# Attention stage of a two-block transformer kernel: queries' products in pieces of eight blocks, keys' rotation moved to the heads' units

## The chip, the cores and the metric

The kernel runs on one core of a Trainium2 chip. The metric is the device time of one execution, in microseconds (us). Before the change the median of three runs is 827.97 us (826.56 to 829.21). Everything is float32 in value; most matrix products are made of three passes over split operands (below).

## The reference, cut to what matters

Two transformer blocks follow one another on 256 tokens of width 1024. The change lies in the second, whose attention has two halves of eight heads each: a dilated attention (`a`, head width 64) and a dense causal one (`b`, head width 96 = 64 without and 32 with rotary position).

```python
proj = xn @ w_in                      # 1024 -> qa, ka, va (512 each), c_q (768), c_kv (256), k_rope (32)
qa, ka = rms(qa), rms(ka)             # per head; then dilated attention, softmax over keys -> out_a
qb = rms_norm(c_q) @ w_uq             # 768 -> 8 heads x 96
kv = rms_norm(c_kv) @ w_ukv           # 256 -> 8 heads x (64 keys without rotary + 64 values)
kb = concat(k_nope, k_rope for every head)
qb, kb = rms(qb), rms(kb)             # per head, 96 wide
qb, kb = rope on the last 32 of each  # x1*cos - x2*sin, x2*cos + x1*sin
out_b = softmax(causal(qb @ kb.T / sqrt(96))) @ vb
h = h + concat(out_a, out_b) @ w_o    # 1024 x 1024
h = h + relu(rms(h) @ w_ff1)**2 @ w_ff2
```

## The kernel before, in words

Weights stream from memory as units of 128 x 2048 numbers (1 MB). Unit `u` lies in slot `u % 4`. SyncE issues its transfer when unit `u - 4` is used up (`unit_used`, L376). ScalarE rounds it into `whi` (`split_hi`, L498), VectorE subtracts that from the raw weights into `wlo` (`split_lo`, L1004), and only then may TensorE use it (`lo_ready`). `ahead(u)` on both engines splits unit `u + 3`. One block of 128 x 128 weights against 256 tokens is three products (`mm3`, L1773 to L1775): high weights by high and by low activations, low weights by high activations. All engines run orders of instructions that are written out by hand; a wait stands in an engine's own order and holds all that is behind it.

The attention stage is written as pairs of heads `p` = 0 to 7 (0 to 3 of half `a`, 4 to 7 of half `b`). For a pair, TensorE makes the logits (`qk`, L2318 and L2320, into banks 3 and 4), VectorE adds bias or mask and finds the maxima (`logits_row`), ScalarE takes the exponentials (`softmax_exp`, L839), VectorE scales them (`normalise`, L1483 to L1488; of the pairs 3, 4, 5 and 7 the second head is ScalarE's, `normalise_second`), TensorE transposes them (`turn`, L2331, into banks 5 and 6), ScalarE copies them (`probs_copy`, L853), TensorE multiplies by the values (`pv`, L2352 to L2356), and ScalarE and VectorE split the result (`heads_hi`, L858; `heads_lo`, L1492, which signals `head_ml`) as input of the output projection.

Between these steps TensorE does work that the pairs do not need at once. The unit `U_UK` gives the keys of half `b` token by token (L2396 to L2398, banks 1 and 2; ScalarE's `keys_copy` signals `uk_ev`). The three units `U_UQ` give the queries of half `b`: 48 blocks, 12 for each of four head pairs `j`, gathered in bank `(U_UQ + j) % 3`, that is 2, 0, 1, 2. ScalarE takes a pair's queries out with three instructions (`queries_evac(j)`, L892 to L894, which signals `uq_ev`). `queries_stats(j)` (L1863) sums their squares, VectorE's `queries_factor(j)` and GpSimd's `head_factors` make the norm of it, and GpSimd's `rotate(j)` (L473 to L476) rotates them. `keys_turned` (L2384) transposes the normalised keys, and `keys_evac` (L882) copies them out. The four units `U_WO` are the output projection, in parts of 12 products each four blocks wide (`wo_part(n, k, tiles, banks)`), which need the split heads (`head_ml`) and a free bank.

The keys' rotary part is one row set for all heads: ScalarE takes sine and cosine (L825, L827), VectorE rotates (`rotary`, L1636 to L1643), TensorE transposes it (`rope_turned`, L2366), ScalarE copies it (`rope_copy`, which signals `krt`).

In the listing, each engine's order can be followed: TensorE's from `qk(0)` (L2387) on, ScalarE's from `filled(U_VA + 1)` (L897), VectorE's from `logits_row(0)` (L1656).

Of the kernel before, what the change touches and what calls it, by code (L numbers as in the profile page):

```python
# [24 lines left out]
P = 128  # L25
T = 256
# [196 lines left out]
def build_blocks(nc, w, xT, pT, par, cst, lvl, sgw, sgb, lnr, rel, oneh, maskb, pos, out):  # L223
    scratch = nc.dram_tensor("bias_scratch", [HEADS, 512], F32, kind="Internal").ap()
    ctx = ExitStack()
    with ctx:
# [263 lines left out]
        def _(act):  # L490
# [330 lines left out]
            heads_sq(2)  # L821
            ahead(U_KA)
            heads_sq(3)
# [3 lines left out]
            A(cosk[64:96, 0, :], ang[64:96, 0, :], ACT.Sin).then_inc(sem("sin"), 1)  # L827
            ahead(U_KA + 1)
# [157 lines left out]
        def _(dve):  # L986
# [586 lines left out]
            V.tensor_scalar(a_, a_, lim, -lim, ALU.min, ALU.max).then_inc(sem("ang"), 1)  # L1573
            ahead(U_KR)
            scaled_heads(2)
            scaled_heads(3)
            ahead(U_KA)
# [53 lines left out]
            def rotary():  # L1631


                dve.wait_ge(sem("sin"), 2)
                sgn = cst_s[64:96, C_SIGN:C_SIGN + 1]
                link(V.tensor_copy(cosq[64:96, 0, :], cosk[64:96, 0, :]))  # L1636
                link(V.tensor_scalar(sinq[64:96, 0, :], sink[64:96, 0, :], col("qb_swap", 0, 64, 96), sgn, ALU.mult, ALU.mult))
                V.tensor_scalar(sink[64:96, 0, :], sink[64:96, 0, :], col("kb_swap", 0, 64, 96), sgn, ALU.mult, ALU.mult).then_inc(sem("rope"), 1)
                dve.wait_ge(sem("rope"), 1)
                o_ = krope[64:96, 0, :]  # L1640
                link(V.scalar_tensor_tensor(o_, k_, col("kb", 0, 64, 96), cosk[64:96, 0, :], ALU.mult, ALU.mult))
                link(V.tensor_tensor(s_, s_, sink[64:96, 0, :], ALU.mult))
                V.tensor_tensor(kr[96:128, 0, :], o_, s_, ALU.add).then_inc(sem("rope"), 1)  # L1643

# [17 lines left out]
            rotary()  # L1662
            keys_sums()
            normalise(1)
# [15 lines left out]
            dve.wait_ge(sem("maskb_in"), 16)  # L1680
            queries_factor(1)
            logits_row(4)
# [3 lines left out]

            dve.wait_ge(sem("unit_used"), U_WO + 1)
            add_wo(0, 0)
            add_wo(1, 1)
            queries_factor(2)  # L1690
            logits_row(5)
# [4 lines left out]

            queries_factor(3)
            logits_row(6)
            dve.wait_ge(sem("unit_used"), U_WO + 2)
            add_wo(2, 2)  # L1700
            add_wo(3, 0)
# [9 lines left out]
            for m, bank in enumerate((1, 2, 0, 3)):  # L1711
# [55 lines left out]
        def _(pe):  # L1767
# [555 lines left out]
            def turn(p):  # L2323
# [3 lines left out]
                if p == 1:  # L2327
# [74 lines left out]
            qk(1)  # L2402
            turn(0)
            for n in range(3):
                u = U_UQ + n
                arrived(u)
                if n == 0:
                    pe.wait_ge(sem("act_lo"), before("lo", "c") + 4)
                for blk in range(16):
                    i = 16 * n + blk  # L2410
                    h, k = divmod(i, 6)
                    j = h // 2
                    b = (U_UQ + j) % RING
                    if h % 2 == 0 and k == 0:
                        if j < 3 and b:
                            pe.wait_ge(sem("uk_ev"), b)
                        elif j < 3:
                            pe.wait_ge(sem("evac0"), FILLS[U_UK][0])
                        else:
                            pe.wait_ge(sem("uq_ev"), 1)  # L2420
                    if blk == 8:
                        pv(n)
                        if n == 0:
                            rope_turned()
                        if n == 2:
                            keys_turned(0)
                    last = mm3(ps[b][:, (h % 2) * T:(h % 2 + 1) * T], u % SLOTS, blk * P, k, k == 0, k == 5)
                    if k == 5 and h % 2 and blk < 15:
                        last.then_inc(sem("uq_mm"), 1)
                used(last)  # L2430
                if n:
                    queries_stats(n - 1)
                qk(2 + n)
                turn(1 + n)
# [11 lines left out]
            for n in range(2):  # L2446
                banks = ((0, 1), (2, 0))[n]
                if n == 0:
                    pe.wait_ge(sem("uq_ev"), 3)
                else:  # L2450
                    pe.wait_ge(sem("uq_ev"), 4)
                    pe.wait_ge(sem("wo_x"), 1)
                wo_part(n, 0, range(4), banks)
                if n:
                    wo_part(n, 1, range(4), banks)
                pv(3 + n)
                if n == 0:
                    keys_turned(1)
                if n == 0:
                    wo_part(n, 1, range(4), banks)  # L2460
                wo_part(n, 2, range(4), banks)
                used(wo_part(n, 3, range(4), banks))
                queries_stats(2 + n)
                qk(5 + n)
                turn(4 + n)

            pe.wait_ge(sem("wo_x"), 2)
            wo_part(2, 0, (0, 1), (1, 2))
# [3 lines left out]
            wo_part(2, 0, (2, 3), (1, 2))  # L2472
            pe.wait_ge(sem("wo_x"), 4)
            wo_part(3, 0, (0, 1), (0, 3))
            wo_part(2, 1, range(4), (1, 2))
            pe.wait_ge(sem("head_l"), 32)
            wo_part(3, 0, (2, 3), (0, 3))
            wo_part(3, 1, (0, 1), (0, 3))
            turn(6)
            wo_part(3, 1, (2, 3), (0, 3))  # L2480
# [3 lines left out]
            wo_part(2, 2, range(4), (1, 2))  # L2484
            wo_part(3, 2, range(4), (0, 3))
            wo_part(2, 3, (0, 1), (1, 2)).then_inc(sem("wo_bank"), 1)
            used(wo_part(2, 3, (2, 3), (1, 2)))
            wo_part(3, 3, (0, 1), (0, 3)).then_inc(sem("wo_bank"), 1)
            used(wo_part(3, 3, (2, 3), (0, 3)))
# [179 lines left out]
```

## Time and profile before

| | |
|---|---|
| median of three runs | 827.97 us |
| the profiled execution: time, span | 827.33 us, 825.5 us |
| TensorE products (PE), of the span | 813.6 us, 99% |
| weight loads (PEld) | 739.2 us, 90% |
| VectorE (DVE) | 584.4 us, 71% |
| ScalarE (ACT) | 464.6 us, 56% |
| GpSimd (POOL) | 112.1 us, 14% |
| DMA | 143.93 MB, mean 174 GB/s |
| chain that ended last | PE 91%, DVE 4%, ACT 3%, DMA 1% |

The span begins with the first instruction and ends with the last; the 1.8 us between it and the execution's time lie around it. A product is told with its start and its length to the modelled end; since products are pipelined, the distance from start to start tells what one costs. The attention stage that the change touches lies at 552 to 642 us.

### The profile page before, as it was taken

The numbers are of one execution on the slowest core, as the hardware profiler recorded it, in microseconds if no ns is written. First come the engines' busy times: TensorE is split into PE (matmuls) and PEld (weight loads), VectorE is DVE, ScalarE is ACT, GpSimd is POOL, SyncE is SP. The second block draws the span as 40 slices with busy tenths as digits, with TensorE's granted clock in tenths as the row PEclk, the third lists the DMA queues.
The fourth block names the chain that finished last, engine by engine and source line by source line (L and its number), as shares of the span: only waits on it lengthen the run. The fifth ranks groups of instructions, "written<-read, shape, count | busy, mean of one in ns | idle before, by whom it ended". The sixth has DMA issues, their size and how long they took to land.

```text
span 825.5 us, 15302 instructions
## 1 busy us (share of the span) xinstructions
PE 813.6 (99%) x6672; PEld 739.2 (90%) x6672; DVE 584.4 (71%) x745; ACT 464.6 (56%) x596; POOL 112.1 (14%) x76
## 2 busy tenths in 40 slices
PE   9999999999999999999999999998999999999998
PEld 7999988999999998888888799987888888888886
DVE  6968994985966587666666687688866875566653
ACT  6769775654443674544444574456676654444442
POOL 0102780660000000000000000000661000000000
PEclk9999999999999999999999999999999999999999
DMA  8845453443554655556555655554331555555541
GB/s 312 289 156 167 165 181 103 160 158 137 176 166 145 225 184 192 175 194 203 180 186 196 201 180 183 169 196 153 104 103 52 204 204 192 177 193 204 194 163 52
DMA packets 23827, 143.93 MB, mean 174 GB/s; under 512 B 2722, under 2 KB 4786, under 8 KB 7376
## 3 DMA queue, kind: packets, MB, share of 16 engines
q1 hardware_dynamic: 22576, 139.47, 49.4%
q0 software_dynamic: 1040, 3.43, 1.2%
q8 instruction: 53, 0.87, 0.4%
q14 instruction: 14, 0.11, 0.0%
q10 hardware_dynamic: 144, 0.04, 0.0%
HBM read 141.87 MB, written 1.06 MB: 173 GB/s over the span
## 4 chain that ended last, share of the span: by engine, by line
PE 91%; DVE 4%; ACT 3%; DMA 1%; issue 0%; SPq 0%; POOL 0%
PE ps L1773 11%; PE ps L1774 11%; PE ps L1775 11%; PE ps L2155 7%; PE ps L2148 7%; PE ps L2064 6%; PE ps L2062 6%; PE ps L2063 6%; PE ps L2153 4%; PE ps L2150 4%; PE ps L1839 1%; PE ps L1946 1%; PE ps L1842 1%; PE ps L1845 1%; DVE wlo L1004 1%; PE ps L1799 1%
## 5 line engine op out<-in xcount | busy, mean ns | idle before, releaser
L1004 DVE TENSOR_TENSOR wlo<-raw,whi 128x2048 fp32r<-128x2048 f32 x128 | 292.7, 2288 | 74.2 <-ACT whi L498 73.0
L498 ACT ACTIVATE whi<-raw 128x2048 fp32r<-128x2048 f32 x128 | 243.7, 1906 | 128.7 <-DMA raw<-w 128.5
L1773 PE MATMUL ps<-xx,whi 128*128 128x256 f32 x840 | 242.5, 289 | 0.0
L1774 PE MATMUL ps<-xx,whi 128*128 128x256 f32 x840 | 238.1, 283 | 0.0
L1775 PE MATMUL ps<-xx,wlo 128*128 128x256 f32 x840 | 238.0, 283 | 0.0
L1773 PEld LDWEIGHTS ps<-xx,whi 128*128 128x128 f32 x840 | 161.5, 192 | 1.8 <-issue 0.5
L1774 PEld LDWEIGHTS ps<-xx,whi 128*128 128x128 f32 x840 | 161.6, 192 | 0.2
L1775 PEld LDWEIGHTS ps<-xx,wlo 128*128 128x128 f32 x840 | 161.5, 192 | 0.0
L2062 PE MATMUL ps<-whi,xx 128*128 128x512 f32 x216 | 84.1, 390 | 0.0
L2063 PE MATMUL ps<-whi,xx 128*128 128x512 f32 x216 | 84.1, 389 | 0.0
L2064 PE MATMUL ps<-wlo,xx 128*128 128x512 f32 x216 | 84.0, 389 | 0.0
L1346 DVE TENSOR_TENSOR work<-ps,work 128x256 f32<-128x256 f32 x64 | 26.8, 420 | 61.3 <-ACT work L726 61.2
L420 POOL TENSOR_TENSOR work<-work 128x512 f32<-128x512 f32 x28 | 57.8, 2085 | 84.2 <-DVE work L1168 45.4
L2155 PE MATMUL ps<-xx,whi 128*128 128x512 f32 x256 | 64.1, 392 | 0.0
L2148 PE MATMUL ps<-xx,whi 128*128 128x512 f32 x256 | 63.3, 389 | 0.0
L2148 PEld LDWEIGHTS ps<-xx,whi 128*128 128x128 f32 x256 | 47.9, 188 | 10.2 <-issue 0.3
L2155 PEld LDWEIGHTS ps<-xx,whi 128*128 128x128 f32 x256 | 46.0, 189 | 8.2
L730 ACT ACTIVATE xx<-work 128x512 fp32r<-128x512 f32 x27 | 17.1, 633 | 57.6 <-DVE work L1368 27.0
L2064 PEld LDWEIGHTS ps<-wlo,xx 128*128 128x128 f32 x216 | 40.6, 188 | 8.4
L2063 PEld LDWEIGHTS ps<-whi,xx 128*128 128x128 f32 x216 | 40.6, 188 | 8.3
L2062 PEld LDWEIGHTS ps<-whi,xx 128*128 128x128 f32 x216 | 40.6, 188 | 8.3
L726 ACT ACTIVATE work<-ps 128x256 f32<-128x256 f32 x64 | 23.9, 373 | 39.7 <-PE ps L2150 35.4
(295 smaller groups left out, 1125.0 us busy)
## 6 DMA issues: line engine op xcount, KB each, us to landing
raw<-w SPq DMA_DIRECT2D x128, 1024.0 KB, 4.9
raw<-w SPq DMA_DIRECT2D x8, 256.0 KB, 7.6
x<-xT SPq DMA_DIRECT2D x4, 256.0 KB, 5.5
raw<-w SPq DMA_DIRECT2D x2, 512.0 KB, 8.3
work<-bias_scratch POOLq DMA_DIRECT2D x1, 1024.0 KB, 6.9
out<-x SPq DMA_DIRECT2D x3, 256.0 KB, 2.4
work<-lnr POOLq DMA_DIRECT2D x1, 512.0 KB, 6.9
work<-sgw POOLq DMA_DIRECT2D x1, 512.0 KB, 7.6
```

The costliest lines, as they stand in the source:

```text
L420: ins = nc.gpsimd.tensor_tensor(v, v, pair[:, :, 1 - d:2 - d].broadcast_to([P, n, half]), ALU.mult)
L498: A(hi, full, ACT.Copy).then_inc(sem("hi_ready"), 1)
L1004: V.tensor_tensor(lo, full, hi.bitcast(F32), ALU.subtract)\
L1773: mm(out, hi, xh[:, tile, :], start=start, stop=False, skip_group_check=skip)
L1774: mm(out, hi, xl[:, tile, :], start=False, stop=False, skip_group_check=skip)
L1775: return mm(out, wlo[:, slot, at:at + width], xh[:, tile, :], start=False, stop=stop, skip_group_check=skip)
L2062: mm(o, xh[:, base + kk, xs], whi[:, slot, wc], start=first, stop=False, skip_group_check=True)
L2063: mm(o, xl[:, base + kk, xs], whi[:, slot, wc], start=False, stop=False, skip_group_check=True)
L2064: return mm(o, xh[:, base + kk, xs], wlo[:, slot, wc], start=False, stop=end, skip_group_check=True)
L2148: mm(o[:, :], whi[:, u % SLOTS, w(k)], xx[:, base + k, :, :], start=k == 0, stop=False)
L2150: last = mm(o[:, 0:T], wlo[:, u % SLOTS, w(k)], xh[:, base + k, :], start=False, stop=k == 7)
L2155: last = mm(o[:, :], whi[:, u % SLOTS, w(k)], xx[:, base + k, :, :], start=False, stop=k == 7, skip_group_check=True)
```

## The change

On TensorE, `rope_turned` moves up behind the keys' unit. The queries' 48 blocks are no longer done unit by unit (16 at a time, with `pv` in the middle) but in six pieces of eight, one ahead of each `qk` and each `pv` of the first three pairs. The queries' banks become `j % 3` (0, 1, 2, 0). The parts of the output projection are spread in smaller pieces: two of them go ahead of `qk(4)`, where none went before. `queries_stats(j)` goes behind the `turn` instead of ahead of the `qk`. The banks of the output projection are renamed to fit.

On ScalarE, sine and cosine go ahead of `heads_sq(2)`; `softmax_exp(0)` goes ahead of `keys_copy(0)`; `rope_copy` and `ahead(U_UK)` go ahead of `softmax_exp(1)`. From the second pair on ScalarE's order is the old one. On VectorE, `rotary` goes up behind `scaled_heads(3)`, the splits of units go one place up, `keys_norm` goes ahead of `normalise(2)`, and `queries_factor` goes behind the `logits_row` of its pair. No instruction is added or dropped.

```diff
--- before.py
+++ after.py
             ahead(U_KR)
-            heads_sq(2)
-            ahead(U_KA)
-            heads_sq(3)
             act.wait_ge(sem("ang"), 1)
             A(sink[64:96, 0, :], red[64:96, 0, :], ACT.Sin).then_inc(sem("sin"), 1)
             act.wait_ge(sem("ang"), 2)
             A(cosk[64:96, 0, :], ang[64:96, 0, :], ACT.Sin).then_inc(sem("sin"), 1)
+            heads_sq(2)
+            ahead(U_KA)
+            heads_sq(3)
...
-                b = (U_UQ + j) % RING
+                b = j % 3
...
             ahead(U_VA + 1)
+            softmax_exp(0)
             keys_copy(0)
-            softmax_exp(0)
             keys_copy(1)
+            rope_copy()
 
             probs_copy(0)
+            ahead(U_UK)
             softmax_exp(1)
             heads_hi(0)
-            rope_copy()
-            ahead(U_UK)
             queries_evac(0)
...
             scaled_heads(2)
             scaled_heads(3)
+            rotary()
             ahead(U_KA)
...
             logits_row(1)
-            rotary()
             keys_sums()
+            ahead(U_UK)
             normalise(1)
             heads_lo(0)
             keys_factor()
 
             logits_row(2)
-            ahead(U_UK)
+            keys_norm()
             normalise(2)
             heads_lo(1)
-            keys_norm()
-
+
+            logits_row(3)
             queries_factor(0)
-            logits_row(3)
...
-            qk(1)
-            turn(0)
...
+            rope_turned()
+            def queries(first, end):
+                for i in range(first, end):
...
+                    if i == 0:
+                        pe.wait_ge(sem("evac0"), FILLS[U_UK][0])
+                    elif i % 12 == 0 and j < 3:
+                        pe.wait_ge(sem("uk_ev"), j)
+                    elif i % 12 == 0:
+                        pe.wait_ge(sem("uq_ev"), 1)
...
+            queries(0, 8)
+            qk(1)
+            turn(0)
+            queries(8, 16)
+            pv(0)
+            queries(16, 24)
+            qk(2)
+            turn(1)
+            queries(24, 32)
+            pv(1)
+            queries(32, 40)
+            qk(3)
+            turn(2)
+            queries_stats(0)
+            queries(40, 48)
+            pv(2)
+            keys_turned(0)
+            pe.wait_ge(sem("uq_ev"), 3)
+            wo_part(0, 0, range(4), (1, 2))
+            wo_part(0, 1, range(4), (1, 2))
+            qk(4)
+            turn(3)
+            queries_stats(1)
+            wo_part(0, 2, range(4), (1, 2))
+            pv(3)
+            keys_turned(1)
+            pe.wait_ge(sem("uq_ev"), 4)
+            wo_part(1, 0, (0, 1), (0, 1))
+            wo_part(1, 1, (0, 1), (0, 1))
+            qk(5)
+            turn(4)
+            queries_stats(2)
+            used(wo_part(0, 3, range(4), (1, 2)))
+            wo_part(1, 2, (0, 1), (0, 1))
+            pv(4)
+            wo_part(1, 3, (0, 1), (0, 1))
+            pe.wait_ge(sem("wo_x"), 1)
+            for k in range(3):
+                wo_part(1, k, (2, 3), (0, 1))
+            used(wo_part(1, 3, (2, 3), (0, 1)))
+            qk(6)
+            turn(5)
+            queries_stats(3)
...
```

TensorE's order behind the keys' unit, before: the second pair's logits (L2318, L2320) and the first pair's transposes (L2331) stand ahead of the first block of queries.

```order
L2318 MATMUL ps<-work 128x128 [waits head_l]
L2318 MATMUL ps<-work 128x128
L2320 MATMUL ps<-work 128x256 x2
L2331 MATMUL ps<-cst_s,work 128x128 [waits head_p]
L2331 MATMUL ps<-cst_s,work 128x128 x5
L1773 MATMUL ps<-xx,whi 128x256 [waits uk_ev,act_lo,lo_ready]
```

The same place after the change begins so; 21 more products of the same three lines (L1773 to L1775) follow:

```order
L2366 MATMUL ps<-cst_s,work 128x64 [waits rope]
L2366 MATMUL ps<-cst_s,work 128x64
L1773 MATMUL ps<-xx,whi 128x256 [waits evac0,act_lo,lo_ready]
L1774 MATMUL ps<-xx,whi 128x256
L1775 MATMUL ps<-xx,wlo 128x256
```

And behind these 24 products stands:

```order
L2318 MATMUL ps<-work 128x128 [waits head_l]
L2318 MATMUL ps<-work 128x128
L2320 MATMUL ps<-work 128x256 x2
L2331 MATMUL ps<-cst_s,work 128x128 [waits krt,head_p]
L2331 MATMUL ps<-cst_s,work 128x128 x5
```

So 24 products of queries and the keys' rotary transpose moved ahead of `qk(1)` and `turn(0)`.

TensorE's order around the first product that waits for the third pair's queries to be out of their bank (`uq_ev`), before: it stands behind the fourth pair's `turn`. Between `keys_turned(0)` (L2384) and these rows stand 24 products of queries.

```order
L1863 MATMUL ps<-cst_s,work 32x1 [waits head_ml,uq_ev]
L1863 MATMUL ps<-cst_s,work 32x1 x15
L2318 MATMUL ps<-work 128x128 [waits q_rot,kb_n,head_l]
L2318 MATMUL ps<-work 128x128
L2320 MATMUL ps<-work 128x256 x2
L2331 MATMUL ps<-cst_s,work 128x128 [waits head_trc,head_p]
L2331 MATMUL ps<-cst_s,work 128x128 x5
L1773 MATMUL ps<-xx,whi 128x256 [waits head_ml,lo_ready,uq_ev]
```

After the change it stands directly behind `pv(2)` and `keys_turned(0)`:

```order
L2352 MATMUL ps<-work 64x128 [waits sq_eps,head_ml,head_trc]
L2352 MATMUL ps<-work 64x128
L2354 MATMUL ps<-work 64x128 x2
L2356 MATMUL ps<-work 64x128 x2
L2384 MATMUL ps<-cst_s,work 96x128 [waits head_l,k_n]
L2384 MATMUL ps<-cst_s,work 96x128 x7
L1773 MATMUL ps<-xx,whi 128x256 [waits head_ml,lo_ready,uq_ev]
```

Nothing stands between the transposes of the keys and the waiting product any more.

ScalarE's order at the same place is one and the same in both kernels. L858 is `heads_hi(2)`, L882 `keys_evac(0)` and `(1)`, L847 and L848 `normalise_second(3)`, L498 the split of the unit `U_WO + 1`, and the first L892 to L894 are `queries_evac(2)`, the second `queries_evac(3)`.

```order
L858 ACTIVATE xx<-ps 128x256 [waits head_pv]
L882 ACTIVATE work<-ps,gkb 96x512 [waits kt_mm] x2
L847 ACTIVATE work<-work 128x128 [waits head_rec]
L848 ACTIVATE work<-work 128x256
L498 ACTIVATE whi<-raw 128x2048 [waits raw_in0]
L892 ACTIVATE work<-ps 32x512 [waits uq_mm]
L893 ACTIVATE work<-ps 96x512
L894 ACTIVATE work<-ps,par_s 96x512
L892 ACTIVATE work<-ps 32x512 [waits unit_used]
```

Nothing moved here.

## Rows read from the trace of the kernel before

**Rows 1.** Longest wait of TensorE in the whole span: total us, times, longest.

```profile
PE ps L2331 <- DVE work L1488: 2.5, 1, 2.5
```

**Rows 2.** Timeline of TensorE at turn(0): start, length, [idle before, releaser].

```profile
573.01 1.44 PE L2331 MATMUL ps<-cst_s,work 128*128 128x128 f32 x6 [2.46 <-DVE work L1488]
574.09 0.56 PE L1773 MATMUL ps<-xx,whi 128*128 128x256 f32 x1
...
578.24 0.44 PE L2352 MATMUL ps<-work 128*64 128x128 f32 x4
```

**Rows 3.** Stretches at 573 to 577: length, TensorE busy (products), granted clock, DMA.

```profile
573.20:573.40 0.20, 0.20 (x3) 0.50 0.87 369
...
576.60:576.80 0.20, 0.20 (x3) 1.00 0.00 0
```

**Rows 4.** Timeline of TensorE, prices of its steps, 579 to 604.

```profile
579.31 0.39 PE L1773 MATMUL ps<-xx,whi 128*128 128x256 f32 x1
...
582.38 0.49 PE L2318 MATMUL ps<-work 64*128 64x128 f32 x4
...
591.71 0.43 PE L1863 MATMUL ps<-cst_s,work 96*32 96x1 f32 x32 [0.86 <-DVE xx L1492]
...
597.41 1.08 PE L2384 MATMUL ps<-cst_s,work 128*96 128x128 f32 x8
598.25 0.36 PE L1773 MATMUL ps<-xx,whi 128*128 128x256 f32 x1
...
601.65 0.71 PE L2318 MATMUL ps<-work 96*128 96x128 f32 x4
...
603.07 0.82 PE L2331 MATMUL ps<-cst_s,work 128*128 128x128 f32 x6
603.69 0.38 PE L1773 MATMUL ps<-xx,whi 128*128 128x256 f32 x1
```

**Rows 5.** Timeline of ScalarE from keys_evac(0) to queries_evac(3).

```profile
598.10 1.26 ACT L882 ACTIVATE work<-ps,gkb 96x512 f32<-96x512 f32 x2
599.25 0.39 ACT L847 ACTIVATE work<-work 128x128 f32<-128x128 f32 x1
...
599.94 1.90 ACT L498 ACTIVATE whi<-raw 128x2048 fp32r<-128x2048 f32 x1
601.87 0.59 ACT L892 ACTIVATE work<-ps 32x512 f32<-32x512 f32 x1
...
603.66 0.59 ACT L892 ACTIVATE work<-ps 32x512 f32<-32x512 f32 x1
```

**Rows 6.** Timeline of TensorE at pv(3) and pv(5).

```profile
606.24 0.44 PE L2352 MATMUL ps<-work 128*64 128x128 f32 x4 [0.86 <-ACT work L853]
...
625.19 0.44 PE L2352 MATMUL ps<-work 128*64 128x128 f32 x4 [0.25 <-ACT work L853]
...
626.00 0.71 PE L2318 MATMUL ps<-work 96*128 96x128 f32 x4
```

**Rows 7.** Timeline of ScalarE at probs_copy(5).

```profile
624.27 0.87 ACT L853 ACTIVATE work<-ps 128x384 f32<-128x384 f32 x2 [0.91 <-PE ps L2331]
```

**Rows 8.** Timeline of VectorE at the split of the unit U_VA+1.

```profile
554.40 2.29 DVE L1004 TENSOR_TENSOR wlo<-raw,whi 128x2048 fp32r<-128x2048 f32 x1 [1.90 <-ACT whi L498]
```

**Rows 9.** Stretch of rotary on VectorE: length, busy (instructions).

```profile
575.53:578.14 2.61, 2.40 (x6) 0.80 0.00 0
```

**Rows 10.** Timeline of VectorE and GpSimd at 605: a split beside a rotation.

```profile
605.01 2.28 DVE L1004 TENSOR_TENSOR wlo<-raw,whi 128x2048 fp32r<-128x2048 f32 x1
605.03 3.39 POOL L474 TENSOR_TENSOR work<-work 32x512 f32<-32x512 f32 x1
```

**Rows 11.** Timeline of TensorE in the first stage.

```profile
12.06 0.70 PE L1890 MATMUL ps<-whi,xx 128*128 128x512 f32 x2 [0.90 <-ACT whi L547]
...
18.50 0.62 PE L1897 MATMUL ps<-wlo,xx 128*128 128x512 f32 x2
```

**Rows 12.** Page, costliest groups: 128x512 products: busy us, mean ns.

```profile
L2155 PE MATMUL ps<-xx,whi 128*128 128x512 f32 x256 | 64.1, 392 | 0.0
```

More of the change, by code:

```diff
@@ L1629, in keys_norm @@
                 ins.then_inc(sem("k_n"), 1)
[L1631 to L1643, printed above, removed]
             def queries_factor(j):
@@ L1680, in _ @@
             dve.wait_ge(sem("maskb_in"), 16)
+            logits_row(4)
             queries_factor(1)
-            logits_row(4)
             ahead(U_UQ + 1)
@@ L1685, in _ @@
             heads_lo(3)
+            logits_row(5)
+            queries_factor(2)
             dve.wait_ge(sem("unit_used"), U_WO + 1)
[L1688 to L1691, printed above, removed]
+            add_wo(0, 1)
+            add_wo(1, 2)
             ahead(U_UQ + 2)
@@ L1695, in _ @@
             ahead(U_WO)
+            logits_row(6)
             queries_factor(3)
-            logits_row(6)
             dve.wait_ge(sem("unit_used"), U_WO + 2)
-            add_wo(2, 2)
-            add_wo(3, 0)
+            add_wo(2, 0)
+            add_wo(3, 1)
             heads_lo(5)
@@ L1710, in _ @@
             dve.wait_ge(sem("wo_x"), 4)
-            for m, bank in enumerate((1, 2, 0, 3)):
+            for m, bank in enumerate((2, 0, 1, 3)):
                 if m % 2 == 0:
@@ L2326, in turn @@
                     pe.wait_ge(sem("head_trc"), 2 * p)
-                if p == 1:
+                if p == 0:
                     pe.wait_ge(sem("krt"), 1)
@@ L2401, in _ @@
             used(last)
-            qk(1)
-            turn(0)
[L2404 to L2410, printed above, removed]
-                    h, k = divmod(i, 6)
[L2412 to L2428, printed above, removed]
-                        last.then_inc(sem("uq_mm"), 1)
[L2430 to L2434, printed above, removed]
@@ new lines, in _ @@
+            rope_turned()
+            def queries(first, end):
+                for i in range(first, end):
+                    n, blk = divmod(i, 16)
+                    h, k = divmod(i, 6)
+                    j, u = h // 2, U_UQ + n
+                    if blk == 0:
+                        arrived(u)
+                    if i == 0:
+                        pe.wait_ge(sem("act_lo"), before("lo", "c") + 4)
+                    if i == 0:
+                        pe.wait_ge(sem("evac0"), FILLS[U_UK][0])
[3 more added lines that the diff above has]
+                        pe.wait_ge(sem("uq_ev"), 1)
+                    last = mm3(ps[j % 3][:, (h % 2) * T:(h % 2 + 1) * T], u % SLOTS, blk * P, k, k == 0, k == 5)
+                    if i % 12 == 11 and j < 3:
+                        last.then_inc(sem("uq_mm"), 1)
+                    if blk == 15:
+                        used(last)
@@ L2444, in wo_part @@
                 return last
[L2446 to L2465, printed above, removed]
+            queries(0, 8)
[41 more added lines that the diff above has]
+            queries_stats(3)
             pe.wait_ge(sem("wo_x"), 2)
-            wo_part(2, 0, (0, 1), (1, 2))
+            wo_part(2, 0, (0, 1), (2, 0))
             pv(5)
@@ L2471, in _ @@
             pe.wait_ge(sem("wo_x"), 3)
-            wo_part(2, 0, (2, 3), (1, 2))
+            wo_part(2, 0, (2, 3), (2, 0))
             pe.wait_ge(sem("wo_x"), 4)
-            wo_part(3, 0, (0, 1), (0, 3))
-            wo_part(2, 1, range(4), (1, 2))
+            wo_part(3, 0, (0, 1), (1, 3))
+            wo_part(2, 1, range(4), (2, 0))
             pe.wait_ge(sem("head_l"), 32)
-            wo_part(3, 0, (2, 3), (0, 3))
-            wo_part(3, 1, (0, 1), (0, 3))
+            wo_part(3, 0, (2, 3), (1, 3))
+            wo_part(3, 1, (0, 1), (1, 3))
             turn(6)
-            wo_part(3, 1, (2, 3), (0, 3))
+            wo_part(3, 1, (2, 3), (1, 3))
             turn(7)
@@ L2483, in _ @@
             pv(7)
[L2484 to L2489, printed above, removed]
+            wo_part(2, 2, range(4), (2, 0))
+            wo_part(3, 2, range(4), (1, 3))
+            wo_part(2, 3, (0, 1), (2, 0)).then_inc(sem("wo_bank"), 1)
+            used(wo_part(2, 3, (2, 3), (2, 0)))
+            wo_part(3, 3, (0, 1), (1, 3)).then_inc(sem("wo_bank"), 1)
+            used(wo_part(3, 3, (2, 3), (1, 3)))
             pe.wait_ge(sem("head_trc"), 16)
```

11 lines of the change are left out of this document (added).

## The prediction

> **What bounds the kernel now.** I read the page's busy shares first: TensorE's products fill 99% of the span and it is 91% of the chain that ended last. Time can be won here only where TensorE waits or runs slowly. So the waits come second. The longest of the whole span is 2.46 us, at L2331, for VectorE's L1488 [rows 1, 2]. That is `turn(0)`, waiting for the first pair's scaled exponentials, because nothing but `qk(1)` stands between the keys' unit and it. Third comes the timeline there. The product behind the six transposes starts 1.08 us after them, and the 24 products from 574.09 to 578.24 take 4.15 us [rows 2], though the same 24 take 3.07 us from 579.31 to 582.38 [rows 4]. The granted clock says why: 0.50 of full speed (1.2 GHz) at 573.20 to 573.40, and 1.00 (2.4 GHz) again at 576.60 [rows 3]; TensorE had stood idle before it fell. Six transposes normally cost 603.69 - 603.07 = 0.62 us [rows 4], so the wait has a second price of (1.08 - 0.62) + (4.15 - 3.07) = 1.5 us. Fourth come the smaller waits of the stage: 0.86 us at `queries_stats(0)` for VectorE's `heads_lo(1)` [rows 4], 0.86 us at `pv(3)` and 0.25 us at `pv(5)` for ScalarE's copies of the transposes [rows 6].
>
> **Prices on TensorE, start to start.** A piece of eight blocks, 3.07 us. A `qk` of half `b`, 603.07 - 601.65 = 1.42 us. A `turn`, 0.62 us. `keys_turned`, 598.25 - 597.41 = 0.84 us, and its last product ends 1.08 us after its start [all rows 4]. A `pv`, 626.00 - 625.19 = 0.81 us [rows 6]. `queries_stats` lasts 0.43 us to its modelled end [rows 4], as start to start between 0.3 and 0.43; I take 0.36. No work is added or dropped, so only waits and clock change.
>
> **The queries ahead of `qk(1)`.** 24 products (3.07 us) and the keys' rotary transpose (579.31 - 578.24 - 0.81 = 0.26 us [rows 2, 4, 6]) now stand ahead of `turn(0)`: 3.33 us against a wait of 2.46. ScalarE takes the first exponentials ahead of the keys' copy, so they are no later than before. The wait goes and with it the slow clock: -2.46 - 1.50. What is late next is `qk(1)`, 3.3 us later, and with it the second pair, which reaches `turn(1)` behind two more pieces of eight; I find more than 1 us of room there. `queries_stats(0)` stood ahead of `qk(3)` and now stands behind `turn(2)`, a `qk` and a `turn` further on, so it finds `heads_lo(1)` done: -0.86. Together **-4.82 us** up to `pv(2)`. `keys_turned(0)` would have started at 597.41; one more piece is done ahead of it, so it starts at 597.41 + 3.07 - 4.82 = 595.66.
>
> **The new wait.** The first product of the output projection goes into banks 1 and 2, so it waits for `queries_evac(2)`. Before, 24 products, `queries_stats(1)`, `qk(4)` and `turn(3)` stood between `keys_turned(0)` and it: 603.69 - 598.25 = 5.44 us. Now nothing does. ScalarE's order at that place has not changed: it needs the end of `keys_turned(0)` for `keys_evac(1)` (half of 599.25 - 598.10, 0.57), then scales the fourth pair (599.94 - 599.25 = 0.69), splits the unit `U_WO + 1` (601.87 - 599.94 = 1.93) and takes out the third pair's queries (603.66 - 601.87 = 1.79) [rows 5]. That is 4.98 us behind the end of `keys_turned(0)`, whose last product ends 0.24 us after TensorE could go on. So TensorE waits **+5.2 us**, from 596.5 to 601.7, whatever VectorE does. Behind the waiting product stand `qk(4)` and all later pairs, so ScalarE and VectorE go idle with it.
>
> **The clock behind it.** A wait of 2.46 us was followed by the fall above; the waits of 0.86 us were not. 5.2 us lies beyond the first, so I expect the fall. I price it like the row: **+1.5 us**. From below it is 0 (no fall). From above I take the first stage: after a wait of 0.90 us at 12.06 the 128x512 products still last 0.62 us at 18.50 [rows 11], against a mean of 0.39 [rows 12]. That is half rate for 6.9 us, a loss of 3.45 us. By the spacing of products, not the clock column, which has no entry that early.
>
> **The stage behind.** Here TensorE is -4.82 + 5.2 + 1.5 = 1.9 us late. In its own order from 601.7: 24 products with the clock's price (4.57), `qk(4)`, `turn(3)`, `queries_stats(1)` (2.40), to 608.7; 12 products (1.54), `pv(3)`, `keys_turned(1)`, to 611.9. `pv(3)` does not wait, since ScalarE took out all queries while TensorE stood and the copy is ready: -0.86. I leave 0.1 for the split of `U_WO + 1`, which VectorE starts behind `logits_row(4)`, just in time. Late by 1.1 us. Then 12 products, `qk(5)`, `turn(4)`, `queries_stats(2)` and the 12 of `wo_part(0, 3)`, to 617.5.
> At `pv(5)` ScalarE comes last again. VectorE adds the output projection's first banks only at 617.5. That is two instructions of 512 columns; a split of 2048 takes 2.28 us [rows 10], so half of it, 1.14, is near and 0 and 2.28 are the bounds; I take 1.2. A split of 2.28 and a reciprocal follow, to 621.2, then ScalarE's part of the scaling (0.69), two splits (3.86) [rows 5] and the copy (0.87) [rows 7]: 626.6, where `pv(5)` started at 625.19. Late by 1.45 us, +0.35. The unit split there (`U_WO + 3`) also holds VectorE's logits of pair 6, so `qk(7)` waits about 0.4 us more (0 to 1): near 627.9 against 626.00 [rows 6]. The last pairs' chain of exponentials, scaling and copies keeps this, and I add 0.1. Sum: -4.82 + 5.2 + 1.5 - 0.76 + 0.35 + 0.4 + 0.1 = **+2.0 us**. The last three together are 0.85, with 0 and 2 as bounds.
>
> **What I cost at nothing.** `rotary` on VectorE, 2.61 us [rows 9], moves into an idle stretch of 1.90 us ahead of the split of the unit `U_VA + 1` [rows 8]. The split comes 0.7 us later, at 557.4, and TensorE needs it near 559.3, half way through the values' unit. Without that cover it would cost 0.7. Sine and cosine move into ScalarE's wait for the keys' unit.
> GpSimd's rotations move against VectorE's splits. One of the three instructions lasts 3.39 us beside a split of 2.28 [rows 10]. The fourth pair's rotation is the one that counts. It starts behind `queries_factor(2)`, near 618, and ends between 621.4 (one such instruction) and 628.2 (three); I take the middle, 624.8, ahead of `qk(7)` at 627.9. In the Trainium skill, "SBUF — State Buffer" (the part on the shared port pair) says that VectorE's instructions with two SBUF inputs and GpSimd's exclude each other for the whole instruction, one being blocked. The trace agrees with its 3.39 us. By this rule each of the three could be blocked in turn, which as an estimate makes `qk(7)` 0.3 us later and the sum 2.3.
>
> **The forecast.** Against the profiled execution: 827.33 + 2.0 = 829.3 us. The runs' median lies 0.64 us above that execution, which gives 830.0. I take 829.7. A difference from 827.97 of up to 0.3% (2.5 us) is what a measurement of this kernel cannot tell from none: 825.5 to 830.5.
>
> **The rivals.**
> *The clock stays low for as long as in the first stage.* For it: the wait is twice as long as the one that was followed by the fall, and the first stage shows half rate for 6.9 us of products. Against it: the recovery at 576.60 came 3.6 us after the restart. It costs 1.95 us more: 831.3 to 831.6, slower. It decides from about 4.5 us of half rate.
> *The clock does not fall, or the end swallows the loss.* For it: the later chain runs on ScalarE, not TensorE. Without 1.5 us: +0.5, 828.2.
> *The new wait does not appear*, because ScalarE has the third pair's queries out in time. Then the gain stays: -4.82 - 0.76 = -5.6, 822.1, faster. For it: `uq_mm` of that pair is signalled at block 36, early. Against it: ScalarE's own order, unchanged, puts `queries_evac(2)` behind `keys_evac(1)`, which needs the transposes directly ahead of the wait.
> *Later waits grow by more*, since the order behind `turn(3)` holds VectorE's additions behind `wo_part(0, 3)`: the upper bound of 2 in place of 0.85, 831.0, slower.
>
> **How the numbers follow.** Forecast 0.47, of which 0.10 falls above 830.5 (its own range is 828.3 to 831.0). Long slow clock 0.27 (0.25 slower, 0.02 same). No fall or swallowed 0.13 (0.12 same, 0.01 faster). No new wait 0.05, faster. Larger later waits 0.08, slower. So faster 0.06, same 0.51, slower 0.43. The range leaves out the case without the new wait and the ends of the clock's cases: 827.4 to 832.3.
>
> **What would show it.** `turn(0)` without a wait, and the granted clock at 1.00 through 573 to 577. A wait of 5.0 to 5.4 us ahead of the first L1773 behind L2384 near 596.5, released by ScalarE's L894. The granted clock at 0.50 after it, for about 3 us. No wait at `pv(3)`, one of 0.3 to 0.6 us at `pv(5)`. The prediction is wrong if that wait is under 4 us, or if the clock stays at 1.00 behind it.

## The result, and the profile after

The changed kernel takes 834.17 us in the median of four runs (832.79 to 835.06), against 827.56 us (826.56 to 829.21) for the kernel before on the same chip. The ratio is 1.0077 [1.0058, 1.0096]: slower, by 6.6 us. The forecast was 829.7 us and no difference that can be measured; the range ended at 832.3. Run again later (`r1_after_again` below) the same kernel gave 832.77 us and 1.0063 [1.0047, 1.0079], 4.8 us behind the kernel before. So the change is slower beyond doubt, by 4.8 to 6.6 us.

The profiled execution of the changed kernel took 834.61 us with a span of 831.6 us. TensorE's products are busy for 815.3 us of it, 98%:

```profile
PE 815.3 (98%) x6672; PEld 739.5 (89%) x6672; DVE 583.9 (70%) x745; ACT 465.2 (56%) x596; POOL 110.9 (13%) x76
...
PE   9999999999999999999999999999798999999998
...
0.00:567.15 567.15, 562.87 (x5010) 1.00 0.53 183
567.15:648.61 81.46, 73.09 (x703) 0.96 0.28 93
648.61:831.60 182.99, 179.34 (x960) 1.00 0.52 178
...
573.00:577.00 4.00, 3.92 (x35) 1.00 0.52 217
603.80:604.80 1.00, 1.00 (x5) 0.50 0.00 0
608.60:609.00 0.40, 0.40 (x3) 0.50 0.00 0
609.40:610.00 0.60, 0.60 (x5) 0.70 0.00 0
```

Above are the page's busy line and its row of TensorE in 40 slices, then windows of TensorE (from:to, length, busy time, products, granted clock, DMA share, GB/s). I cut both spans at the same two instructions, the first product of `qk(0)` and the first of the second feed-forward unit. The stage between them lasts 81.46 us; before, it goes from 565.82 to 642.52:

```profile
565.82:642.52 76.70, 71.48 (x704) 0.98 0.29 98
```

So 4.76 us of the 6.1 us between the spans lie in the stage, 0.01 behind it, and 1.33 ahead of it. Ahead of `qk(0)` TensorE's program is the old one, and over the twelve profiles of this study `qk(0)` starts anywhere between 564.86 (`e2_evac2_early`) and 567.15. I take those 1.33 us for chance and not for the change (see what stays open, below). The windows from 573 on answer to [rows 3]: where the clock had been at 0.50, it is at 1.00; it is at 0.50 (1.2 GHz) 30 us later instead, for 6.1 us, from the restart at 603.73 to about 609.8.

The waits of TensorE in the changed kernel (line, releaser, us in total, times, longest), and the timeline at those that the prediction speaks of:

```profile
PE ps L1773 <- ACT work L894: 5.2, 1, 5.2
PE ps L2352 <- DVE nt L1451: 2.0, 1, 2.0
...
PE ps L2148 <- DVE work L1368: 1.1, 1, 1.1
...
PE ps L2331 <- DVE work L1488: 0.3, 1, 0.3
...
575.29 0.73 PE L2331 MATMUL ps<-cst_s,work 128*128 128x128 f32 x5
...
597.46 1.08 PE L2384 MATMUL ps<-cst_s,work 128*96 128x128 f32 x8
...
603.73 0.58 PE L1773 MATMUL ps<-xx,whi 128*128 128x256 f32 x1 [5.19 <-ACT work L894]
...
609.02 0.63 PE L2318 MATMUL ps<-work 96*128 96x128 f32 x2
...
631.27 0.44 PE L2352 MATMUL ps<-work 128*64 128x128 f32 x4 [2.03 <-DVE nt L1451]
```

The reader is to see three things. The wait of 2.46 us at `turn(0)` [rows 1, 2] is gone: 575.29 has no bracket. The new wait of 5.19 us stands where it was foreseen, behind `keys_turned(0)`, for the last instruction of `queries_evac(2)`. And `pv(5)` waits 2.03 us, where it waited 0.25 [rows 6], with another releaser: no longer ScalarE's copy, but L1451, VectorE's `queries_factor(3)`.

**The balance of the stage.** Gone: 2.46 and its slow clock 1.50, 0.86 at `queries_stats(0)`, 0.86 at `pv(3)`, 0.25 at `pv(5)`; together 5.93. New: 5.19, 2.03, 0.28 at `turn(2)`, and 2.70 of clock (from `e7_fill22` below). That is 10.20, and 10.20 - 5.93 = 4.27. The other 0.49 of 4.76 is what is left by difference: starts of the new order's smaller pieces, none of which I can name.

### The profile page after: what moved, and what is told of

It reads as the page before. It is cut to its first block, busy times and chain, and to the rows that moved or that the text cites. A ratio compares the mean times of both kernels' runs of the same rounds, so it can differ in the third digit from the quotient of the medians.

```text
span 831.6 us, 15303 instructions
## 1 busy us (share of the span) xinstructions
PE 815.3 (98%) x6672; PEld 739.5 (89%) x6672; DVE 583.9 (70%) x745; ACT 465.2 (56%) x596; POOL 110.9 (13%) x76
## 4 chain that ended last, share of the span: by engine, by line
PE 47%; DVE 4%; ACT 2%; issue 1%; POOL 0%
PE ps L2155 5%; PE ps L2148 5%; PE ps L2064 5%; PE ps L2062 5%; PE ps L2063 5%; PE ps L1773 3%; PE ps L1774 3%; PE ps L1775 3%; PE ps L2153 3%; PE ps L2150 3%; DVE wlo L1004 1%; ACT whi L498 1%; PE ps L1799 1%; PE ps L1804 1%; PE ps L1800 1%
## 5 line engine op out<-in xcount | busy, mean ns | idle before, releaser
L498 ACT ACTIVATE whi<-raw 128x2048 fp32r<-128x2048 f32 x128 | 243.7, 1905 | 128.2 <-DMA raw<-w 128.2
L1773 PE MATMUL ps<-xx,whi 128*128 128x256 f32 x840 | 243.3, 290 | 5.2 <-ACT work L894 5.2
L1775 PE MATMUL ps<-xx,wlo 128*128 128x256 f32 x840 | 238.6, 284 | 0.0
L1773 PEld LDWEIGHTS ps<-xx,whi 128*128 128x128 f32 x840 | 161.9, 193 | 7.4 <-ACT work L894 5.4
L1775 PEld LDWEIGHTS ps<-xx,wlo 128*128 128x128 f32 x840 | 162.0, 193 | 0.0
L2148 PE MATMUL ps<-xx,whi 128*128 128x512 f32 x256 | 63.4, 390 | 1.1 <-DVE work L1368 1.1
L2148 PEld LDWEIGHTS ps<-xx,whi 128*128 128x128 f32 x256 | 47.8, 188 | 11.5 <-issue 1.5
```

The source lines that it names most:

```text
L498: A(hi, full, ACT.Copy).then_inc(sem("hi_ready"), 1)
L1773: mm(out, hi, xh[:, tile, :], start=start, stop=False, skip_group_check=skip)
L1775: return mm(out, wlo[:, slot, at:at + width], xh[:, tile, :], start=False, stop=stop, skip_group_check=skip)
L2148: mm(o[:, :], whi[:, u % SLOTS, w(k)], xx[:, base + k, :, :], start=k == 0, stop=False)
```

## The experiments

Lengths of the stage are taken as above; before 76.70 us, after 81.46 us. The ratio to the kernel before stands with each.

### Whose wait is it at `pv(5)`: `e1_factor3_first`

```diff
-            logits_row(6)
             queries_factor(3)
+            logits_row(6)
```

> The changed kernel with one step of VectorE's order put back: queries_factor(3) ahead of logits_row(6). In the changed kernel's trace pv(5) waits 2.03 us for queries_factor(3), because VectorE does it behind logits_row(6). Theory (this wait sets the end of the stage): pv(5) waits only for ScalarE's copy again, 0.2 to 0.5 us, and the time falls by 1.5 to 2.0 us against the changed kernel, to about 832.4 us. Rival (ScalarE's and VectorE's chain of pair 6 is what counts, and the wait at pv(5) only stands in front of it): qk(7) or turn(6) waits instead and the time falls by less than 0.5 us.

Measured: 830.98 us (829.09 to 832.14), ratio 1.0040 [1.0026, 1.0053]; stage 78.98. TensorE's waits:

```profile
PE ps L1773 <- ACT work L894: 5.2, 1, 5.2
PE ps L2352 <- ACT work L853: 0.7, 2, 0.6
...
PE ps L2318 <- DVE work L1470: 0.3, 1, 0.3
```

One moved call takes the 2.03 us away. What is left there is 0.57 us for ScalarE's copy at `pv(5)` and 0.32 us at `qk(7)`: what the prediction had priced (+0.35 and +0.4; here +0.32 and +0.32). So both the theory and its rival hold in part: the wait for `queries_factor(3)` goes, and a smaller one appears at `qk(7)`. The median falls by 3.2 us against 834.17 and by 1.8 against the later 832.77, where 1.5 to 2.0 were expected; the profiled execution, 829.09 us, is the fastest of the five. `pv(5)` writes bank 7, from which `queries_factor(3)` reads the sums, so it waits for `sq_eps` 4. In the changed kernel VectorE comes to it last of all:

```profile
627.22 2.29 DVE L1004 TENSOR_TENSOR wlo<-raw,whi 128x2048 fp32r<-128x2048 f32 x1 [0.93 <-ACT whi L498]
629.42 0.34 DVE L1470 CUSTOM_DVE_ANT_0 work<-ps,work,nt 128x128 f32<-128x128 f32 x1
...
630.97 0.16 DVE L1451 TENSOR_SCALAR nt<-ps 128x4 f32<-128x4 f32 x1
```

That is the changed kernel's VectorE: the split of `U_WO + 3` (which itself waits for ScalarE's), the logits of pair 6, and only then an instruction of 0.16 us that could have run since `queries_stats(3)`. The split stood ahead of this instruction before the change too; what the change put ahead of it is the logits, 1.55 us from 629.42 to 630.97. Of the stage's 2.48 us, 1.46 - 0.32 = 1.14 come from these waits. Most of the rest is the clock: behind the same wait of 5.19 us the 24 products took 4.25 us here (601.90 to 606.15) and 5.29 us in the changed kernel (603.73 to 609.02). The clock was at 0.50 for 2.9 us behind the restart here, against 6.1:

```profile
602.00:605.00 3.00, 3.00 (x15) 0.53 0.00 0
...
605.40:605.80 0.40, 0.40 (x6) 1.00 0.00 0
```

### Is ScalarE's order the cause of the 5.19 us: `e2_evac2_early`

```diff
-                queries_evac(i - 1)
+                if i == 2:
+                    queries_evac(1)
+                    queries_evac(2)
```

> The changed kernel with one step of ScalarE's order moved: queries_evac(2) directly behind queries_evac(1), so ahead of probs_copy(2), the keys' copies and the split of the unit U_WO + 1. Theory (the wait of 5.19 us at the first product of the projection and the slow clock behind it, 2.5 us, make the change slower): both vanish, -7.2 to -7.7 us against the changed kernel, to about 826.7 us, granted clock 1.00 through 603 to 610. Rival (the rest of the stage is bound by ScalarE and VectorE, so that TensorE only waits later): new waits of 3 us and more at qk(4), turn(3) or pv(3), and a gain of under 4 us.

Measured: 825.41 us over 11 runs, ratio 0.9967 [0.9954, 0.9980], stage 74.92. The wait is gone and no other takes its place; `pv(5)` keeps 2.05 us. TensorE's largest wait in the stage (its lines are two further down than in the changed kernel), and the clock behind it:

```profile
PE ps L2354 <- DVE nt L1453: 2.1, 1, 2.1
...
621.50:623.00 1.50, 1.50 (x10) 0.59 0.00 0
623.00:625.00 2.00, 2.00 (x8) 0.50 0.00 0
```

With the wait and its clock, 5.19 + 2.70 = 7.9 us could have gone; the stage is 6.54 shorter. The rest is a low clock in this profile that the changed kernel's lacks: behind the 2.05 us TensorE goes on at 620.85, and from about 621.8 to 625.1 the clock is at 0.50 (the 0.59 is a mean over the fall), where it stays at 1.00 behind the 2.03 us of the changed kernel. So the expected 1.00 held where the old wait had been, and not behind `pv(5)`. The third pair's queries are complete half way through the piece behind `pv(1)`, near 589.7, and ScalarE begins to take them out at 601.9 in the changed kernel; only their place in its order made TensorE stand.

### Both: `e3_both`

> Both steps of the two runs before, queries_evac(2) early and queries_factor(3) ahead of logits_row(6). Theory (two separate waits on TensorE's path): the gains add, about -9.3 us against the changed kernel, to 824.9 us, 2.7 us below the kernel before. Rival (one chain behind both): not more than the larger of the two alone, 826.7 us.

Both edits together: 824.14 us (821.95 to 824.91), ratio 0.9949 [0.9934, 0.9963], stage 72.22. TensorE's largest waits in the stage (the lines are two further down than in the changed kernel):

```profile
PE ps L2354 <- ACT work L853: 0.7, 2, 0.6
...
PE ps L2320 <- DVE work L1472: 0.3, 1, 0.3
```

The page gives TensorE 99%. The gains add: the stage is 9.24 us shorter than the changed kernel's, and the two edits alone gave 2.48 and 6.54. Both edits keep the order on TensorE as the change made it. So the rest of the change was worth 76.70 - 72.22 = 4.5 us in these profiles (by the medians, 827.65 and 824.14, 3.5 us; the profiled execution is the fastest of the five). Two orders on the other engines, ScalarE's that was left as it was and VectorE's that was moved, turned it into a loss of 4.8.

### What does the low clock cost: `e5_fill` and `e7_fill22`

Both add products of an identity by itself, whose result nothing reads, between `keys_turned(0)` and the wait, so that TensorE does not stand idle: 44 and 22 of them.

```diff
             keys_turned(0)
+            idle_products(6, 22)
             pe.wait_ge(sem("uq_ev"), 3)
```

> The changed kernel with 44 products of the identity into a free bank between keys_turned(0) and the wait for the queries' copy; nothing else changes. They fill the wait without shortening it. Theory (2.5 us of the loss are the clock that falls in the 5.2 us of idleness): granted clock 1.00 through 603 to 610, the 24 products behind the wait take 3.1 us and not 5.3, and the time falls by 1.5 to 2.5 us, to about 832 us. Rival (the slow stretch lies beside waits that would come anyway): the clock stays up but the time falls by less than 0.5 us, since pv(5) waits for longer.

Measured: 836.40 us, ratio 1.0099 [1.0082, 1.0115], stage 83.14. The filler was too long: a product of it costs 0.22 us and not half of that, so the 44 last 9.75 us (597.67 to 607.42) and themselves push the stage. The clock stayed at full speed and the 24 products behind took 2.95 us, but the time does not tell what the clock costs. Hence the second:

> The changed kernel with 22 products of the identity between keys_turned(0) and the wait for the queries' copy. The run with 44 showed that one takes 0.22 us at full clock, so that 44 (9.7 us) overran the wait; 22 fill 4.8 of its 5.2 us. Theory (the clock that falls in the idleness is a loss of its own, on top of the wait): a wait of 0.3 to 0.6 us is left, the clock stays at 1.00, the 24 products behind take 3.1 us and not 5.3, and the time falls by 2 to 2.5 us against 834.2, to about 832 us. Rival (the loss by the clock is swallowed at pv(5)): pv(5) waits 4 us instead of 2.0 and the time stays within 0.5 us.

Measured: 831.85 us over 6 runs, ratio 1.0051 [1.0034, 1.0068], stage 78.76.

```profile
602.11 0.39 PE L1773 MATMUL ps<-xx,whi 128*128 128x256 f32 x1 [0.28 <-ACT work L894]
...
605.07 0.50 PE L2318 MATMUL ps<-work 96*128 96x128 f32 x3
...
602.20:605.00 2.80, 2.80 (x24) 1.00 0.00 0
```

This is the cleanest comparison of the study. The first product of the projection starts 36.57 and 36.58 us behind `qk(0)` in the two kernels, so the release itself comes at the same moment; the long wait behind it is the same (2.05 us and 2.03 us at `pv(5)`); and the 24 products take 2.96 us instead of 5.29. The stage is 2.70 us shorter: that is the price of the low clock in this profile. The prediction had 1.5. The medians of the runs are nearer to each other, 831.85 against 834.17 and 832.77, so over many executions the price is rather 1 to 2.3 us, and against the later set it can't be told from nothing: the intervals [1.0034, 1.0068] and [1.0047, 1.0079] overlap. The profiled execution is the fastest of its six (829.09 us) and the only one whose mean granted clock over the span is 1.000. The other five have 0.995 to 0.998, which points to a low stretch in them too; no profile shows where.

### Undo one move of TensorE: `e4_qk4_first`

`qk(4)`, `turn(3)` and `queries_stats(1)` go back between `keys_turned(0)` and the wait.

```diff
             keys_turned(0)
+            qk(4)
+            turn(3)
+            queries_stats(1)
             pe.wait_ge(sem("uq_ev"), 3)
             wo_part(0, 0, range(4), (1, 2))
             wo_part(0, 1, range(4), (1, 2))
-            qk(4)
-            turn(3)
-            queries_stats(1)
```

> The changed kernel with one step of TensorE's order put back: qk(4), turn(3) and queries_stats(1) stand again between keys_turned(0) and the projection's first parts; ScalarE and VectorE as in the changed kernel. Theory (the parts of the projection were moved ahead of steps that had covered ScalarE's 5 us): the wait at L1773 falls from 5.19 us by the 2.4 us of these steps less their own waits, to 2 to 3 us, and the time by 2.5 to 4 us against the changed kernel's 834.2, to 830 to 832 us. Rival (the pieces of eight and the new banks cost the time, not the place of the projection's parts): within 1 us of 834.2 us.

Measured: 829.85 us over 11 runs, ratio 1.0025 [1.0013, 1.0036], stage 79.29.

```profile
PE ps L2352 <- DVE nt L1451: 2.0, 1, 2.0
PE ps L1773 <- ACT work L894: 1.7, 1, 1.7
PE ps L2318 <- issue: 1.0, 1, 1.0
```

The 5.19 us shrink to 0.96 + 1.66, not to nothing. `qk(4)` now needs the keys that ScalarE has just begun to copy: the profile names no releaser, but `keys_evac` runs from 596.75 to 598.01 and `qk(4)` starts at 598.10. So the old cover gains 2.2 us of the stage in this profile, and moving ScalarE's three instructions 6.5. The clock behind the 1.66 us:

```profile
602.40:606.00 3.60, 3.60 (x23) 0.71 0.00 0
606.00:607.50 1.50, 1.50 (x9) 0.56 0.00 0
```

Both are means over windows in which the clock changes: it stays at 1.00 for 1.6 us behind the restart at 602.34 and is at 0.50 for the 3.4 us after that. A second stretch at 0.50 lasts 3.4 us from 627.8, behind the wait of 2.02 us at `pv(5)`; the changed kernel has none there. So the 2.2 us say too little: by the ratios of the runs (1.0025 against 1.0063 and 1.0077) the old cover gives back 3.1 to 4.3 us.

### One part of the change alone: `e6_rotation_alone`

The kernel before with only sine, cosine and `rotary` at their new places.

> The kernel before with only the keys' rotation moved: sine and cosine ahead of heads_sq(2) on ScalarE, rotary behind scaled_heads(3) on VectorE. TensorE's order as before. Theory (the rotation is covered at both places, and turn(0)'s wait has nothing to do with it): the first part of the stage up to turn(0) within 0.2 us of before, VectorE 2.6 us freer ahead of normalise(1), and the time within 1 us of 827.6 us; the wait of 0.86 us at queries_stats(0) shrinks. Rival (the 0.7 us later split of U_VA + 1, or the table of sines loaded early, holds TensorE): a new wait near 559 us and +0.7 us or more.

Measured: 826.77 us over 11 runs, ratio 0.9986 [0.9977, 0.9996], stage 74.84. VectorE takes the split of `U_VA + 1` at 555.47, and TensorE does not wait for it. So the move costs nothing, as priced. Of the 1.86 us less in the stage, 0.33 are a shorter wait at `queries_stats(0)` (0.53 for 0.86). The other 1.5 are not the rotation's: `turn(0)` waits the same 2.46 us, but here no low clock follows it:

```profile
PE ps L2331 <- DVE work L1488: 2.5, 1, 2.5
...
573.00:577.00 4.00, 3.63 (x30) 1.00 0.33 139
```

Against [rows 3]: the same wait, at the same distance from `qk(0)`, once followed by 0.50 and once by 1.00. The other executions bear this out: the mean granted clock over the span is 1.000 in four of the eleven of this kernel, and 0.997 to 0.999 in all 49 executions of the kernel before that ran beside the experiments.

### Two further steps: `e8_copy5_early` and `e9_norm2_first`

`e3_both` still waits 0.57 us at `pv(5)` for ScalarE's copy, and 0.27 us at `turn(2)`. The first of these kernels puts `probs_copy(5)` ahead of `ahead(U_WO + 1)` on ScalarE:

```diff
-            ahead(U_WO + 1)
             probs_copy(5)
+            ahead(U_WO + 1)
```

> The kernel of run e3_both (both waits mended) with probs_copy(5) ahead of the split of U_F2 on ScalarE, instead of behind it. In e3_both pv(5) waits 0.57 us for this copy and qk(7) 0.32 us for VectorE's logits of pair 6. Theory (the two splits ahead of the copy hold pv(5)): the wait at pv(5) goes, -0.5 us against e3_both, to about 823.6 us. Rival (VectorE's logits of pair 6 set the end of this stretch): qk(7) waits 0.8 us instead and the time is the same as e3_both's 824.1 us.

Measured: 822.87 us, ratio 0.9940 [0.9924, 0.9956], stage 72.21. The stage is that of `e3_both` to 0.01 us: the wait of `pv(5)` goes from the copy to VectorE (0.49 us, L1453, two lines down from L1451). The rival was right that VectorE takes over, but not on the place: `qk(7)` waits 0.38 us, not 0.8. The intervals of the ratios of this kernel and of `e3_both` overlap. The second, from `e3_both` too, undoes one move of the change on VectorE:

```diff
-            keys_norm()
             normalise(2)
             heads_lo(1)
+            keys_norm()
```

> The kernel of run e3_both with keys_norm back behind heads_lo(1), as before the change, so that normalise(2) no longer waits for it. Theory (keys_norm, 1.9 us and GpSimd's factor ahead of it, is what turn(2) waits 0.27 us for): the wait at turn(2) goes, -0.3 us, to about 823.8 us. Rival (heads_lo(1) or another step becomes late, or keys_turned(0) now waits for keys_norm): no gain.

Measured: 822.62 us (821.96 to 823.43), ratio 0.9941 [0.9927, 0.9954], stage 71.89. The wait of `turn(2)`, 0.27 us, is gone, and the stage is 0.33 us shorter than that of `e3_both`. It is the shortest stage of the study, though the runs can't tell this kernel from `e8_copy5_early` (0.9941 and 0.9940): it keeps the change's order on TensorE, and is 5.4 us faster than the kernel before in runs on the same chip.

### The changed kernel again: `r1_after_again`

> The changed kernel once more, unaltered, for a second profile of it. Its first profile holds 1.33 us more than before's ahead of qk(0), where the code is the same, with one wait of 1.13 us at 383 us behind a late transfer of weights. Theory (that wait is chance): it is absent or elsewhere, qk(0) starts between 564.8 and 566.5 us as in the other profiles, and the stretch from qk(0) to the first product of U_F2 is 81 to 82 us again (78.9 to 80.5 if the half rate behind the wait lasts only 3.3 us). Rival (the new program delays its own first half): qk(0) at 567 us or later.

Measured: 832.77 us (831.61 to 834.73), ratio 1.0063 [1.0047, 1.0079], stage 81.49 against 81.46, the same waits (0.27, 5.19, 2.05), and the clock still at 0.50 at 608 to 609. So the stage is reproduced to 0.03 us, while the medians of the two sets of runs lie 1.4 us apart. `qk(0)` starts at 566.58, 0.08 above what the theory allowed and below the rival's 567. The wait at L2148 is there again, with 0.5 us for 1.1.

## Why the prediction was wrong, point by point

The way was right and the size was wrong by more than the range allowed: +2.0 us was forecast for the stage, a difference too small to be told from none, and 4.76 measured.

| term | predicted | measured |
|---|---|---|
| gain up to `keys_turned(0)` | -4.82 | -4.35 |
| wait for `queries_evac(2)` | +5.2 | +5.19 |
| clock behind it | +1.5 | +2.70 |
| `pv(3)` | -0.76 | -0.86 |
| `pv(5)` | +0.35 | +1.78 |
| `qk(7)` | +0.4 | 0 |
| the last pairs | +0.1 | 0.0 |
| left by difference | | +0.3 |
| sum | +2.0 | +4.76 |

**The step that failed is "At `pv(5)` ScalarE comes last again".** It followed ScalarE's chain to the copy and stopped there. `pv(5)` waits for three semaphores, and the change had moved the sender of one, `queries_factor(3)`, behind `logits_row(6)`, 1.55 us of VectorE's time behind a split that had stood ahead of it before too. The prediction had followed `queries_factor(2)` to GpSimd's rotation, but not asked who waits for `queries_factor(3)`. The wait grew by 2.03 - 0.25 = 1.78 us against 0.35; `qk(7)` then waits for nothing more, so the last three terms together are 1.78 against 0.85. `e1_factor3_first` shows it: with that one call back, the terms are +0.32 and +0.32, which is what the step had worked out for ScalarE and for VectorE's logits; the moved call itself cost 2.03 - 0.57 - 0.32 = 1.14 us. The rival "later waits grow by more" had a size near this (the bound of 2 for the last three terms), but gave another cause and 0.08 of the chance.

**The clock's term was mis-sized: 1.5 predicted, 2.70 measured** in this profile (`e7_fill22`). It took the price from the wait of 2.46 us, though the wait here is twice as long, and then gave the larger bound (3.45, from [rows 11, 12]) a rival's place. By the prediction's own point of decision, 4.5 us of half rate, that rival is the nearer: half rate lasts 6.1 us in both profiles of the changed kernel. That it came near is luck, for its source was misread. The 0.62 us of [rows 11] are the length of two products (x2), from the start of the first to the end of the second. One by one, the 30 products from 12.06 to 18.95 last 0.39 us in the mean, as in [rows 12], and start every 0.23 us: full rate. The first stage shows no slow stretch behind its wait of 0.90 us, so no row stood behind the 6.9 us of half rate and the bound of 3.45. What the runs showed in its place is 6.1 us of half rate and a price of 2.70.

**How the misses add up.** Between +2.0 and +4.76 lie 1.20 us of the clock, 0.93 of the last three terms, 0.47 of the gain (next point) and the 0.3 left over, less 0.10 at `pv(3)`. With the first two alone the forecast would have been 831.8 us, still within the range; with all of them 832.5, just outside. The 834.17 of the first set hold 1.8 us more that are not in the stage.

**The gain was 0.47 smaller.** `keys_turned(0)` starts 30.31 us behind `qk(0)` with 24 more products ahead of it than before, where it started at 31.59: 31.59 + 3.07 - 30.31 = 4.35. Of the missing 0.47, 0.28 is a wait at `turn(2)` for `normalise(2)`, which the change puts behind `keys_norm`; the prediction had not looked at that exchange. `e9_norm2_first` takes it away. The remaining 0.2 I can't place.

**What held.** `turn(0)` has no wait and runs at full clock. The wait of 5.19 us came as it was worked out from ScalarE's order, and so did its cause: in `e2_evac2_early` the whole of it goes. `pv(3)` does not wait. `rotary`, sine and cosine cost nothing (`e6_rotation_alone`). GpSimd's last rotation ends at 627.1, inside the bounds of 621.4 and 628.2, and nothing waits for it (the lower bound was worked out wrongly, from one instruction where three follow one another). One of the three took 3.33 us, beside a split of 2.53 us; the other two met no split and took 1.27 and 1.40 us. The Trainium skill's "SBUF — State Buffer" (the shared port pair) says that whichever starts first, a VectorE instruction with two SBUF inputs or one of GpSimd's, holds the pair for its whole length, and the other blocks. The trace agrees: the split started first, at 621.93, and GpSimd's instruction ended 1.15 us after it.

**What did not hold of the signs named.** The clock was at 0.50 for 6.1 us, not about 3, and `pv(5)` waited 2.03 us, not 0.3 to 0.6.

**What stays open.** 1.8 us of the first set's 6.6 are not in the stage. 1.33 of them are ahead of `qk(0)` in the profiled execution, where one wait of 1.1 us at L2148 stands behind a late transfer; the second set shows no such remainder. Six profiles of kernels with the same program up to `qk(0)` (`e1_factor3_first`, `e2_evac2_early`, `e3_both`, `e7_fill22`, `e8_copy5_early`, `e9_norm2_first`) have no wait at L2148, and `e6_rotation_alone`, whose TensorE program is the old one, has one of 0.8 us. So the program does not bring it by itself; that it is chance is argued from this, not shown. Nor is it shown what decides for how long the clock stays low behind a wait, or in which executions.

## What to carry to other kernels

When an instruction is moved later, list every semaphore that it sends and every waiter of each, not only the one whose chain is being priced; an instruction of 0.16 us cost 1.1 us because it was put behind the logits of a pair. When work is moved that used to cover another engine's delay, move that engine's instructions in the same edit: here three copies taken one pair earlier turn a loss of 0.6 to 0.8% into a gain of 0.3%, and a second moved call makes it 0.5%. And the low clock behind a wait is a term with two ends, nothing and here 2.7 us, that differ from one execution to the next: it belongs in the range whole, not in a rival beside it.

## What the runs showed of the hardware that I had not expected

- Whether the clock falls behind a wait, and for how long, is not fixed by the wait. Behind a wait of 5.19 us the same 24 products took 5.29 us (changed kernel) and 4.25 us (`e1_factor3_first`), against 2.96 us with the gap filled. Behind a wait of 2.46 us the clock was at 0.50 in one profile [rows 3] and at 1.00 in another (`e6_rotation_alone`); behind one of 2.02 to 2.05 us at `pv(5)` it went to 0.50 in two (`e2_evac2_early`, `e4_qk4_first`) and stayed at 1.00 in four (the changed kernel both times, `e7_fill22`, `e5_fill`).
- A shorter wait does not buy less of it in proportion, and the fall can come after TensorE has gone on. Behind 1.66 us (`e4_qk4_first`, where one of 0.96 us had ended 2.6 us earlier) the clock was at 1.00 for 1.6 us and then at 0.50 for 3.4; behind 2.05 us (`e2_evac2_early`) it fell about 0.9 us after the restart, for 3.4 us. Behind 5.19 us it was at 0.50 from the first product on, for 6.1 us twice and for 2.9 us once (`e1_factor3_first`).
- A product of a 128x128 float32 identity by itself costs 0.22 us start to start at full clock (44 in 9.75 us), where one of the kernel's rounded products of 128x256 costs 0.12 (24 in 2.96).
